# Two more weight tiles of the second dense block split and multiplied ahead of the block, and one second-half pass moved forward

### What does this kernel compute?

```python
# gla_mixer, its end
o = o * lax.rsqrt(jnp.mean(jnp.square(o), axis=-1, keepdims=True) + LN_EPS)
o = o.reshape(B, T, GLA_DV) * norm_g * jax.nn.silu(r.astype(jnp.float32))
return o.astype(x.dtype) @ w_out, s_new
# reference(), per layer
yp = layer_norm(DN_ALPHA * yp + mp, ln_g[i, 0], ln_b[i, 0])
yp = layer_norm(DN_ALPHA * yp + swiglu(yp, ffn_w_gu[i], ffn_w_down[i]), ln_g[i, 1], ln_b[i, 1])
```

### What does the change do?

Four tiles, not two, are rounded and split in the GLA phase. The third and fourth lie in memory that the GLA's scaled keys used (`z`, `lb`), so ScalarE waits for the last state products before it writes them; their half-0 passes run behind the last transposes. Tiles five and six are loaded in the GLA phase too. In the block, the first tile's half-1 pass comes fifth, ahead of the fifth tile's half-0 pass.

```diff
-RAW, RING, AHEAD, BEGUN = 4, 8, 2, 2
+RAW, RING, AHEAD, BEGUN, LOADED = 4, 8, 2, 4, 6
+BANK0 = 2
...
             for hf in range(2):
-                self.passes += [(at + i, hf) for i in range(n - tail, n)]
+                mine = [(at + i, hf) for i in range(n - tail, n) if (at + i, hf) not in self.passes]
+                if s == 0 and hf == 0 and begun:
+                    mine.insert(begun, (0, 1))
+                self.passes += mine
...
-        own_high, own_low = sb("w_high", [P, RING - AHEAD, KT, P], F32R), sb("w_low", [P, RING - AHEAD, KT, P], F32R)
+        own = sb("w_own", [P, RING - AHEAD, 2, KT, P], F32R)
+        kept = cst["w_next"] if begun else own
...
-            ORDER.append(("next", 0))
+            ORDER += [("next", 0), ("ahead", 0)]
...
     ORDER.append(("next", 1))
-    ORDER += [("rec", TILES - 1), ("norm", TILES - 1), ("oT", TILES - 1), ("gate", TILES - 1)]
+    ORDER += [("rec", TILES - 1), ("norm", TILES - 1), ("oT", TILES - 1), ("next", 2), ("next", 3),
+              ("gate", TILES - 1)]
...
+        own_at = -(-nc.sbuf_base // 32) * 32
+        z = sb("z", [P, GH, NTOK])
+        lb = sb("lb", [P, GH, SEQ])
+        own = cst["w_next"] = nc.alloc_sbuf_tensor_at("w_next", [P, BEGUN - AHEAD, 2, KT, P], F32R, offset=own_at)
...
+        def next_high(act, u):
+            act.wait_ge(cst["w_in"]["t1"][u], 64 if paired(next_units[u]) else 16)
+            nc.scalar.copy(next_parts(u)[0], raw[:, u]).then_inc(cst["pre_high"]["t1"], 1)
+
+        def next_low(pool, u):
+            pool.wait_ge(cst["pre_high"]["t1"], u + 1)
+            nc.gpsimd.tensor_tensor(next_parts(u)[1], raw[:, u], next_parts(u)[0].bitcast(F32),
+                                    ALU.subtract).then_inc(cst["pre_low"]["t1"], 1)
...
+            for u in range(RAW, LOADED):
+                sp.wait_ge(cst["pre_low"]["t1"], u - RAW + 1)
+                load_unit(sp, raw, cst["w_in"]["t1"], u, next_units[u])
...
+                if kind == "ahead":
+                    for u in range(AHEAD, BEGUN):
+                        next_low(pool, u)
...
+                elif kind == "ahead":
+                    act.wait_ge(kv_done, CPT * len(KV))
+                    filled(act, ("att", TILES - 1))
+                    for u in range(AHEAD, BEGUN):
+                        next_high(act, u)
...
-                    early=RAW, cast=AHEAD, begun=BEGUN)
+                    early=LOADED, cast=BEGUN, begun=BEGUN)
```

More of the change, by code:

```diff
@@ L1466, with __init__ @@
 class Walk:
-    def __init__(self, stages, bounds):
+    def __init__(self, stages, bounds, begun):
         self.units, self.passes, self.norms, self.first = [], [], [], []
@@ L1531, in phase_trunk @@
 def phase_trunk(nc, io, ps, cst, name, xT, X, H, stages, bounds, store, early=0, cast=0, begun=0, moved=None, then=None):
-    walk = Walk(stages, bounds)
+    walk = Walk(stages, bounds, begun)
     units, passes, norms = walk.units, walk.passes, walk.norms
@@ L1544, in phase_trunk @@
     src = {"x": X, "h": H}
+    bank0 = BANK0 if begun else 0
     with ExitStack() as ctx:
@@ L1575, in high @@
             s = (u + TURN) % RING
-            return cst["w_high"][:, s] if s < AHEAD else own_high[:, s - AHEAD]
+            return cst["w_high"][:, s] if s < AHEAD else (kept if s < BEGUN else own)[:, s - AHEAD, 0]
         def low(u):
             s = (u + TURN) % RING
-            return cst["w_low"][:, s] if s < AHEAD else own_low[:, s - AHEAD]
+            return cst["w_low"][:, s] if s < AHEAD else (kept if s < BEGUN else own)[:, s - AHEAD, 1]
         def split(eng, u):
@@ L1608, in psum @@
         def psum(i):
-            return ps[:, (i + begun) % STAT, 0:width(passes[i][1])]
+            return ps[:, (i + bank0) % STAT, 0:width(passes[i][1])]
         def both_parts(i):
-            return ps[:, (i + begun) % STAT, 0:2 * FOLD].rearrange("p (a n) -> p n a", a=2)
+            return ps[:, (i + bank0) % STAT, 0:2 * FOLD].rearrange("p (a n) -> p n a", a=2)
         def gates_folded(i):
@@ L1755, in _ @@
                     if hf == 0:
-                        ins = folded_product(nc, ps[:, (i + begun) % STAT], high(u)[:, k, :], low(u)[:, k, :], a, k, t.kc, at)
+                        ins = folded_product(nc, ps[:, (i + bank0) % STAT], high(u)[:, k, :], low(u)[:, k, :], a, k, t.kc, at)
                         continue
@@ L1866, in _ @@
         def _(dve):
-            own = 0
+            steps = 0
             def after(ins):
-                nonlocal own
-                own += 1
+                nonlocal steps
+                steps += 1
                 ins.then_inc(dve_own, 1)
-                dve.wait_ge(dve_own, own)
+                dve.wait_ge(dve_own, steps)
             def mean_by_token(t):
@@ L2058, in sem @@
             return cst["sems"].new("g_" + name)
+        own_at = -(-nc.sbuf_base // 32) * 32
+        z = sb("z", [P, GH, NTOK])
+        lb = sb("lb", [P, GH, SEQ])
+        own = cst["w_next"] = nc.alloc_sbuf_tensor_at("w_next", [P, BEGUN - AHEAD, 2, KT, P], F32R, offset=own_at)
         v = sb("v", [P, NT, D_MODEL])
-        z = sb("z", [P, GH, NTOK])
         as_ = sb("as", [P, GH, NB])
-        lb = sb("lb", [P, GH, SEQ])
         ep_at = nc.sbuf_base
@@ L2110, in phase_gla, with next_parts @@
         SPREAD, SO = 2, 5
+        def next_parts(u):
+            return (cst["w_high"][:, u], cst["w_low"][:, u]) if u < AHEAD else (own[:, u - AHEAD, 0], own[:, u - AHEAD, 1])
+        def next_high(act, u):
[5 more added lines that the diff above has]
+                                    ALU.subtract).then_inc(cst["pre_low"]["t1"], 1)
         def bank(step, f=0):
@@ L2211, in _ @@
                     for u in range(AHEAD):
-                        pool.wait_ge(cst["pre_high"]["t1"], u + 1)
-                        nc.gpsimd.tensor_tensor(cst["w_low"][:, u], raw[:, u], cst["w_high"][:, u].bitcast(F32),
-                                                ALU.subtract).then_inc(cst["pre_low"]["t1"], 1)
+                        next_low(pool, u)
+                if kind == "ahead":
+                    for u in range(AHEAD, BEGUN):
+                        next_low(pool, u)
         @block.tensor
@@ L2365, in next_pass @@
                 for kk in range(KT):
-                    ins = folded_product(nc, ps[:, BEGUN + u], cst["w_high"][:, u, kk, :], cst["w_low"][:, u, kk, :], X, kk, KT)
+                    ins = folded_product(nc, ps[:, BANK0 + u], next_parts(u)[0][:, kk, :], next_parts(u)[1][:, kk, :], X, kk, KT)
                 ins.then_inc(cst["pre_mm"], 1)
@@ L2494, in _ @@
                         for u in range(AHEAD):
-                            act.wait_ge(cst["w_in"]["t1"][u], 64 if paired(next_units[u]) else 16)
-                            nc.scalar.copy(cst["w_high"][:, u], raw[:, u]).then_inc(cst["pre_high"]["t1"], 1)
+                            next_high(act, u)
[3 more added lines that the diff above has]
+                    for u in range(AHEAD, BEGUN):
+                        next_high(act, u)
                 elif kind == "sgate":
```

### Where does the old version spend its time?

How to read it: one execution, slowest core, us unless ns; L and a number is a source line. 1 busy time by engine, 2 the same in 40 slices (tenths; PEclk the granted TensorE clock), 3 DMA queues, 4 the chain that set the end, 5 groups by cost and what they waited for, 6 DMA issues and landing times. The chain is left out here.

```text
span 1764.5 us, 35479 instructions
## 1 busy us (share of the span) xinstructions
PE 1631.3 (92%) x13658; PEld 1429.0 (81%) x13658; DVE 729.4 (41%) x1364; ACT 577.6 (33%) x1142; POOL 723.1 (41%) x503
## 2 busy tenths in 40 slices
PE   6998889698899888999999999998979999999997
PEld 6998777476666677999999988987658899999996
DVE  2111011555455669332232267136659523223234
ACT  3221001255454435422222224126534532222323
POOL 6641231343255446644344336412126644434420
PEclk9999999799999999999999999998979999999998
DMA  8326885255454543533333222324223333333211
GB/s 211 103 80 170 282 271 162 75 181 155 139 162 149 152 120 120 167 120 108 110 119 96 84 64 69 99 83 155 61 71 109 96 110 93 91 89 99 85 32 49
DMA packets 297280, 211.42 MB, mean 120 GB/s; under 512 B 34148, under 2 KB 290328, under 8 KB 296600
## 3 DMA queue, kind: packets, MB, share of 16 engines
q1 hardware_dynamic: 279000, 175.69, 33.4%
q0 software_dynamic: 7552, 20.06, 3.6%
q10 hardware_dynamic: 10560, 13.41, 2.8%
HBM read 199.02 MB, written 18.42 MB: 123 GB/s over the span
## 5 line engine op out<-in xcount | busy, mean ns | idle before, releaser
L1670 POOL TENSOR_TENSOR w_low_t<-w_raw,w_high_t 128x1024 fp32r<-128x1024 f32 (+1 forms) x126 | 298.7, 2380 | 296.3 <-ACT w_high_t L1778 296.3
L1511 PE MATMUL ps<-x_parts,w_high_t 128*128 128x512 f32 x720 | 262.5, 403 | 16.3 <-POOL w_low_t L1670 15.7
L1758 PE MATMUL ps<-x_parts,w_high_t 128*128 128x264 f32 x720 | 205.1, 285 | 0.0
L1760 PE MATMUL ps<-x_parts,w_low_t 128*128 128x264 f32 x720 | 204.4, 284 | 0.0
L1759 PE MATMUL ps<-x_parts,w_high_t 128*128 128x264 f32 x720 | 204.4, 284 | 0.0
L1513 PE MATMUL ps<-x_parts,w_low_t 128*128 128x256 f32 x720 | 204.3, 284 | 0.0
L1511 PEld LDWEIGHTS ps<-x_parts,w_high_t 128*128 128x128 f32 x720 | 138.2, 192 | 47.9 <-POOL w_low_t L1670 16.5
L1778 ACT CAST w_high_t<-w_raw 128x1024 fp32r<-128x1024 f32 (+1 forms) x126 | 127.9, 1024 | 135.6 <-PE ps L1760 118.3
L1670 POOL TENSOR_TENSOR w_low_ahead<-w_raw,w_high_ahead 128x1024 fp32r<-128x1024 f32 (+1 forms) x40 | 95.1, 2380 | 132.2 <-ACT w_high_ahead L1778 132.2
L1513 PEld LDWEIGHTS ps<-x_parts,w_low_t 128*128 128x128 f32 x720 | 138.5, 192 | 0.1
L1758 PEld LDWEIGHTS ps<-x_parts,w_high_t 128*128 128x128 f32 x720 | 135.4, 188 | 2.9
(11 more groups left out here) (392 smaller groups left out, 3914.0 us busy)
## 6 DMA issues: line engine op xcount, KB each, us to landing
w_raw<-in_ffn_w_gu SPq DMA_DIRECT2D x88, 512.0 KB, 3.7
pages<-in_cache_slc SPq DMA_DIRECT2D x192, 128.0 KB
rows<-in_cache_cmp SPq DMA_DIRECT2D x123, 128.0 KB, 5.5
w_raw<-in_ffn_w_down SPq DMA_DIRECT2D x32, 448.0 KB, 3.7
w_raw<-in_gla_w_in SPq DMA_DIRECT2D x24, 512.0 KB, 3.7
rows<-in_cache_cmp ACTq DMA_DIRECT2D x70, 128.0 KB, 6.2
pages<-in_cache_slc POOLq DMA_DIRECT2D x64, 128.0 KB, 2.9
w_raw<-in_ffn_w_down SPq DMA_DIRECT2D x16, 512.0 KB, 4.0
```

What stands on the lines that cost most here:

```text
L1511: nc.tensor.matmul(bank[:, 0:2 * FOLD].rearrange("p (a n) -> p a n", a=2), high, parts[2][:, :, at, 0:FOLD], start=(k == 0), stop=False)
L1670: nc.gpsimd.tensor_tensor(low(u)[:, 0:k], raw[:, u % RAW, 0:k], high(u)[:, 0:k].bitcast(F32), ALU.subtract).then_inc(low_done, 1)
L1758: nc.tensor.matmul(psum(i), high(u)[:, k, :], a[0][:, at, c], start=(k == 0), stop=False)
L1760: ins = nc.tensor.matmul(psum(i), low(u)[:, k, :], a[0][:, at, c], start=False, stop=(k == t.kc - 1))
```

### How fast was the old version?

| what | us |
|---|---|
| median of three runs | 1770.71 |
| the profiled execution's own time | 1766.21 |
| span of the profile | 1764.5 |
| TensorE busy | 1631.3 (92%) |
| VectorE busy | 729.4 (41%) |
| ScalarE busy | 577.6 (33%) |
| GpSimd busy | 723.1 (41%) |
| mean granted TensorE clock | 0.959 of full |

### What was expected?

TensorE, short of split weights between attention and the second dense block, was to finish the half-0 passes 5.4 us sooner, with the TensorE-bound rest shifting whole: 1770.7 - 5.4 = 1765.3 us, range 1761.8 to 1768.8.

### Faster or slower?

The kernel needs nearly the same time, 0.4% less.

The changed kernel takes 1763.72 us (median of eight runs, 1760.09 to 1767.38), the kernel before 1770.57 (eight runs, 1769.48 to 1772.65): 6.85 us less, ratio 0.996 with a 95% interval of 0.9949 to 0.9971. The forecast was 1765.3 us, 1761.8 to 1768.8. The profiled execution of the changed kernel took 1760.09 us.

A forecast was written before the change was run, and what follows sets the result against it.

The forecast's parts named there:

- TensorE's schedule around the barrier: Attention phase to output product: passes three and four fill the 10.06 us idle; half-0 passes end near 1331.2, 5.4 us sooner.
- the extra splitting in the attention phase would meet idle engines: Near 1294 to 1300 us, the added split work was to meet idle ScalarE and GpSimd; no size given.
- Of the 5.4 us I keep about all, as the norm chain starts when its sums are in: At the first layer norm behind the half-0 passes: about all of the 5.4 us was to be kept.
- The moved second-half pass is worth nothing itself: First tile's half-1 pass, moved behind the barrier: only leaves TensorE idle longer under the norm chain, worth nothing.
- The rest shifts whole: Rest of the kernel: bound by TensorE and shifts whole, 1770.7 - 5.4 = 1765.3 us.
- The case for no gain: Sooner tile-nine split slows VectorE's sums, gate passes restart slowly, barrier delayed: 1771.5 us; within 0.2% 0.18, slower 0.04.

The follow-up runs named there:

- its parent: All of the change except that the first tile's half-1 pass stays behind the eight half-0 passes; 1765.40 us, ratio to the kernel before 0.9973.

### Why was the prediction right, and in which steps it was not?

In what follows, a pass is the product of one weight tile with one half of the tokens; half 0 (256 tokens) comes first and half 1 (264 tokens) second. Each weight tile must be split into two parts on ScalarE and GpSimd before its passes. The barrier is the one between the attention phase and the dense block that begins with the output product.

**The main cause.** Two more weight tiles of the output product are split and multiplied before the barrier, and two more are loaded there, so TensorE finishes the half of the tokens whose layer norm starts first about 6 us sooner behind the barrier. These two parts together, with the half-1 pass left in its old place, take 5.52 us off the stretch from the attention phase's end to the result (437.78 to 432.26 us in the traces). Moving the pass takes off 1.84 more, 430.42 in all. The whole kernel went from 1770.57 to 1763.72 us, a ratio of 0.996 (0.9949 to 0.9971).

**TensorE's schedule around the barrier: right.** The forecast put two passes of 2.83 us into the 10.06 us that TensorE stood idle, the moved pass behind the barrier, the fifth tile at the moment of its split, and a wait of 2 us for the seventh, whose load is still asked for behind the barrier. The trace shows waits of 0.41 and 1.30 us, and half 0 done 16.45 us behind the barrier (1332.06 - 1315.61) against 22.45 before (1336.61 - 1314.16): 6.0 us sooner, 5.4 forecast. The forecast's own terms give 5.7: a seventh tile ready at 1325.24 and two passes of 2.83 us end at 1330.9, not 1331.2. About 2 of the 6.0 us are clock: the third and fourth tiles' passes took 7.63 us behind the long idle (1317.65 to 1325.28) against 5.66 for two passes at the higher clock, and the changed kernel has no slow pass there (granted clock 1.00, 0.67 before). That the extra splitting in the attention phase would meet idle engines held too, as that phase grew by 0.19 us.

**"Of the 5.4 us I keep about all, as the norm chain starts when its sums are in": too large for this stage.** The mean product of the first norm came only 4.24 us sooner. With the half-1 pass left in its old place it came 5.61 us sooner (25.35 to 19.74), so the step holds for the tiles done ahead, and it is the moved pass that takes some of it back. Moving the pass released the ninth tile to GpSimd, whose split from 1328.77 to 1331.37 fell on VectorE's work for the norm: 1.38 us instead of 0.43 for an addition with both operands in SBUF. The forecast had this as part of its case against itself, but left it out of the sum. With the pass put back the stage was 1.37 us shorter; with only the ninth tile's split held back it was 0.87 us shorter, that addition took 0.43 us again, and TensorE's wait ahead of the mean fell from 1.61 to 0.67 us. The remaining 0.5 us was not separated; candidates are the moved pass's own addition in VectorE's queue (0.41 us) and the other moments at which the seventh and eighth tiles' splits met the sums. The Trainium skill, in "SBUF — State Buffer", section "Who interferes with whom", says that a VectorE instruction with two SBUF inputs contends with a GpSimd instruction that reads SBUF, and that one with at most one SBUF input does not, outside the two-port modes. By that rule the addition that takes one operand from PSUM should be untouched, and the trace agrees: 0.41 us within the ninth tile's split.

**"The moved second-half pass is worth nothing itself": wrong, and the step that failed.** The forecast followed only the first norm. The kernel before also stalls 2.79 us ahead of the second norm's variance product and then runs for a while at 1.2 GHz (granted clock 0.50 from 1380.70 to 1382.70, a mean of 0.85 over 11.3 us). Behind the split of x, GpSimd had four weight tiles to split, and the last one stretched a VectorE subtraction to 2.06 us. With one tile split long before, three are left, the subtraction takes 0.43 us, the stall is 1.15 us, and the clock stays at 1.00. All eight traces agree: 2.06 or 2.07 us in the four with four splits behind x, 0.42 or 0.43 us in the four with three. The pass moved alone into the kernel before gives just this, a stage shorter by 3.22 us, and nothing ahead of it (the stage to the first mean grows by 0.63). Of the 3.22 us, 1.64 are waiting, and the other 1.6 or so are half clock. A pair of kernels without the moved pass prices the clock alone at 1.48 us: with the stall of 2.78 us the stage took 25.04 us, and with the stall removed, by placing the product one pass later, 20.78 us at a granted clock of 1.00. That placing is no gain by itself, as 2.65 us then came back where TensorE overtook the split of x.

**The rest shifts whole: right.** From the first half-1 gate pass to the first transpose of the result both traces take the same, 339.65 us before and 339.68 us after.

**The case for no gain** expected some 9 us of idle under the norm and a slow restart at the gate passes behind it, together with slower sums. The slower sums came, the rest did not: the half-1 passes fill TensorE there (busy 21.05 of the 24.30 us from 1332.00 to 1356.30), its longest wait is 1.64 us, and from 1356.30 to 1385.20 the granted clock was 1.00. That the forecast of the whole came out near the truth is in part luck, since two errors had opposite signs: 4.24 us in place of 5.4 at the first norm, and 3.22 us in place of none at the second.

**The parts do not add up, and need not.** The early loads alone took 0.35 us off the stretch: TensorE still stood idle for 10.06 us and then had two passes to do before it could use them. The whole change without the early loads took 1.93 us off, less than the 2.74 us of the moved pass alone, since the fifth tile then arrived after a wait of 7.82 us. Only together do the ahead tiles and the loads of their successors move the end of half 0.

### What carries over to other kernels?

Work pulled across a barrier is worth only as much as its successor is also ready: pull the next loads with it, and price the pair, not each part. When a pass is moved, follow what its end releases (here a weight slot, and so a split on GpSimd) into every later stage, and look at what VectorE does at that moment; the same early split cost 0.87 us in one place and saved 3.2 in another. Where whole runs spread by several us, count stages of the traces from a common mark, as changes of half a microsecond then become plain.

### What did the runs show of the hardware that was not expected?

A wait of 2.8 us on TensorE was followed by a stretch at half clock in all three kernels that had it (granted clock 0.85, 0.86 and 0.85 in the next 11.3 us); a wait of 1.15 us in the same place was not (1.00 in the three that had it), and with the longer wait taken away by placing the product one pass later the clock was 1.00 too. A product of 0.71 us behind a wait can thus cost 1.5 us more in the passes after it, which no row of waits shows.

The part of the kernel that no edit was aimed at varies more than the change is worth: the first pass that the attention phase does ahead for the next block began at 1293.62 us in the profiled run of the kernel before and at 1295.37 to 1301.62 in the six experiments, while the stages behind it repeat within some tenths where no edit acts. One stretch does not: from that first pass to the barrier the kernel with the late variance product took 21.83 us at a mean granted clock of 0.87, and its parent 20.74 us at 0.92. Why the earlier part varies was not looked into.
